# Weights of the feed-forward part loaded as pairs of panels, one 2 MB DMA for each pair

## The edit

Panels 51 to 180 are loaded in twos. Each pair takes two slots that lie next to each other in memory, has rows of 16 KB for each partition, and is one DMA of 2 MB from a second array `w_twos`, laid out on the host so that the row of both panels is contiguous. The last two panels stay single. There are ten pairs of slots (20 slots; slot 21 is no longer used from panel 51 on), taken in the order of their latest use: (17, 18), (19, 14), (20, 15), (8, 9), and so on. A pair is issued when both its slots are free: it waits for the later of the two products, and, where one of its slots is loaded for the first time (slots 14 and 15), for `oa_mm` too. TensorE waits once for each pair.

```diff
--- before.py
+++ after.py
@@ -88,6 +88,8 @@
 FREED = HIS + 2
 HIGH_SLOTS = [RING + EXTRA + 1 + i for i in range(FREED)]
 N_HIGH = FIRST + RING
+PAIR_SPOTS = [(2 * i, 2 * i + 1) for i in range(RING // 2)] + [
+    (HIGH_SLOTS[0], HIGH_SLOTS[1]), (HIGH_SLOTS[2], RING + 2), (HIGH_SLOTS[3], RING + 3), (RING + 1, RING)]
 X_SEMS = 4
 
 
@@ -121,6 +123,16 @@
     return n // 5 if n < FIRST else n - FIRST + KL
 
 
+def is_paired(n):
+
+    return N_GU <= n < N_ALL - 2
+
+
+def leads(n):
+
+    return n - (n - N_GU) % 2 if is_paired(n) else n
+
+
 def places():
 
     place = [n % RING for n in range(N_HIGH)]
@@ -128,21 +140,33 @@
     place += [after[i % len(after)] for i in range(N_MORE - N_HIGH)]
     ring = [after[(N_MORE - N_HIGH + i) % len(after)] for i in range(len(after))]
     cycle = [RING, RING + 1] + ring[:BETWEEN] + list(range(RING + 2, RING + EXTRA)) + ring[BETWEEN:]
-    place += [cycle[i % len(cycle)] for i in range(N_ALL - N_MORE - 1)]
+    place += [cycle[i % len(cycle)] for i in range(N_GU - N_MORE - 1)]
     place.insert(N_ONCE, RING + EXTRA)
+    latest = {p: n for n, p in enumerate(place)}
+    twos = sorted(PAIR_SPOTS, key=lambda two: max(latest.get(p, 0) for p in two))
+    for n in range(N_GU, N_ALL, 2):
+        place += twos[(n - N_GU) // 2 % len(twos)]
     latest, before = {}, []
     for n, p in enumerate(place):
         before.append(latest.get(p))
         latest[p] = n
+    for n in range(N_GU, N_ALL - 2, 2):
+        known = [b for b in before[n:n + 2] if b is not None]
+        before[n] = max(known) if known else None
     return place, before
 
 
 PLACE, BEFORE = places()
 
 
+def before_all(n):
+
+    return all(PLACE[m] in PLACE[0:n] for m in (n, n + 1))
+
+
 def landings(n):
 
-    return PLACE[0:n + 1].count(PLACE[n])
+    return sum(PLACE[leads(m)] == PLACE[leads(n)] and (not is_paired(m) or leads(m) == m) for m in range(leads(n) + 1))
 
 
 def two_pi_pieces():
@@ -205,7 +229,7 @@
     return np.tile(m, (2, 1))
 
 
-def build(nc, x_t, x_own_in, positions, small_in, matrices_in, mask_in, buckets, rel_bias, w_first, w_stream, out):
+def build(nc, x_t, x_own_in, positions, small_in, matrices_in, mask_in, buckets, rel_bias, w_first, w_stream, w_twos, out):
     ctx = ExitStack()
     with ctx:
         base = nc.sbuf_base + 31 & ~31
@@ -231,6 +255,7 @@
         spots = ([8 * i for i in range(RING)] + [A + kb for kb in (72, 64, 0, 16, 40)]
                  + [HI0 + 8 * i for i in range(HIS)] + [A + 8, A + 24])
         raw = [sb(f"raw{i}", kb, [P, 2048]) for i, kb in enumerate(spots)]
+        wide = {two[0]: sb(f"wide{two[0]}", spots[two[0]], [P, 4096]) for two in PAIR_SPOTS}
         low = [sb(f"low{i}", kb, [P, 2048], F32R) for i, kb in enumerate(spots[:RING])]
         high = [sb(f"high{i}", HI0 + 8 * i, [P, 2048], F32R) for i in range(HIS)]
 
@@ -348,6 +373,9 @@
             return high[k % HIS]
 
         def quarter_of(n, c):
+            if is_paired(n):
+                at_ = 2048 * (n - leads(n)) + 512 * c
+                return wide[PLACE[leads(n)]][:, at_:at_ + 512]
             return raw[PLACE[n]][:, 512 * c:512 * c + 512]
 
 
@@ -394,8 +422,13 @@
         @block.sync
         def _(sync):
             def load(n):
+                if leads(n) != n:
+                    return
                 if BEFORE[n] is not None:
                     sync.wait_ge(used, BEFORE[n] + 1)
+                    if is_paired(n) and not before_all(n):
+
+                        sync.wait_ge(E["oa_mm"], KL)
                 elif n in range(N_HIGH, N_HIGH + FREED):
 
                     sync.wait_ge(used, FIRST)
@@ -412,7 +445,10 @@
                 elif n > N_MORE:
 
                     sync.wait_ge(E["oa_mm"], KL)
-                if n == N_ALL - 1:
+                if is_paired(n):
+                    if leads(n) == n:
+                        sync.dma_start(wide[PLACE[n]][:, :], w_twos[(n - N_GU) // 2]).then_inc(w_in[PLACE[n]], 16)
+                elif n == N_ALL - 1:
                     for half in range(2):
                         columns = slice(1024 * half, 1024 * half + 1024)
                         sync.dma_start(raw[PLACE[n]][:, columns], w_stream[stream_no(n), :, columns]
@@ -1093,7 +1129,8 @@
         def _(pe):
             def product(n, dst, st, k0, first, last):
 
-                pe.wait_ge(w_in[PLACE[n]], 16 * landings(n))
+                if leads(n) == n:
+                    pe.wait_ge(w_in[PLACE[n]], 16 * landings(n))
                 for c in range(4):
                     if c == 2 and n == N_ALL - 1:
                         pe.wait_ge(tail_in, 16)
@@ -1458,6 +1495,9 @@
         wo[0:WO_EARLY], panels(ukv[:, :, NOPE:].reshape(LORA, -1), LORA), wo[WO_EARLY:],
         np.concatenate([gate, up], axis=1).reshape(-1, P, 2048), panels(a["w_down"][0], DFF)])
 
+    twos = w_stream[stream_no(N_GU):stream_no(N_ALL - 2)].reshape(-1, 2, P, 2048).transpose(0, 2, 1, 3)
+    w_twos = twos.reshape(-1, P, 4096)
+
     sinks = np.repeat(a["sinks"][0].reshape(S_PAIRS, 2).T, T, axis=0)
     small = np.concatenate([a[n][0].reshape(-1, P).T for n in (
         "g_mix_pre", "g_mix_post", "g_ffn_pre", "g_ffn_post", "g_ckv", "g_cq")]
@@ -1466,7 +1506,7 @@
     nc = bacc.Bacc("TRN2", target_bir_lowering=False, num_devices=1, dynamic_dma_scratch_size=1024)
     shared = {"small": np.ascontiguousarray(small), "matrices": fixed_matrices(), "buckets": bucket_rows(),
               "rel_bias": np.ascontiguousarray(a["rel_bias"]), "w_first": w_first,
-              "w_stream": np.ascontiguousarray(w_stream)}
+              "w_stream": np.ascontiguousarray(w_stream), "w_twos": np.ascontiguousarray(w_twos)}
     maps = []
     for core in range(CORES):
         tokens = token_order(core)
@@ -1479,6 +1519,6 @@
          for n, v in maps[0].items()}
     out = nc.dram_tensor("y_t", (P, KD, T), F32, kind="ExternalOutput").ap()
     build(nc, d["x_t"], d["x_own"], d["positions"], d["small"], d["matrices"], d["mask"], d["buckets"], d["rel_bias"],
-          d["w_first"], d["w_stream"], out)
+          d["w_first"], d["w_stream"], d["w_twos"], out)
     r = run_bass_kernel_spmd(nc, maps, core_ids=list(range(CORES)))
     return np.concatenate([r.results[c]["y_t"].transpose(2, 1, 0).reshape(T, D) for c in range(CORES)])[None]
```

## The program it belongs to

```python
def reference(x, positions, ..., w_o, g_mix_post, g_ffn_pre, w_gate, w_up, w_down, g_ffn_post):
    h = rms_norm(x, g_mix_pre)
    proj = h @ w_in
    ...                                   # latent attention and sliding-window attention
    mix = jnp.concatenate([out_a, out_b], axis=-1) @ w_o
    x = x + rms_norm(mix, g_mix_post)
    h = rms_norm(x, g_ffn_pre)
    ff = (jax.nn.silu(h @ w_gate) * (h @ w_up)) @ w_down
    return x + rms_norm(ff, g_ffn_post)
```

## Where the time went without the edit

| | before |
|---|---|
| time, median of 3 runs | 597.47 us (596.82 to 600.6) |
| the profiled execution's own time | 598.43 us |
| its span, slowest core (core 0) | 596.6 us |
| the spans of all cores | 584.2 to 596.6 us |
| PE busy | 497.2 us (83%) |
| DMA moved | 189.30 MB, 317 GB/s over the span |
| weight panels, time from issue to landing | 1024.0 KB each, median 32.2 us |
| chain of waits, shares | PE 54%, DMA 40% |

### One profiled run, no edit

How to read it: one execution, slowest core, us unless ns; L and a number is a source line. 1 busy time by engine, 2 the same in 40 slices (tenths; PEclk the granted TensorE clock), 3 DMA queues, 4 the chain that set the end, 5 groups by cost and what they waited for, 6 DMA issues and landing times.

```text
span 596.6 us, 5483 instructions; the slowest of 8 cores (584.2 to 596.6 us)
## 1 busy us (share of the span) xinstructions
PE 497.2 (83%) x2280; PEld 229.9 (39%) x2280; DVE 108.6 (18%) x216; ACT 103.7 (17%) x209; POOL 60.6 (10%) x78
## 2 busy tenths in 40 slices
PE   4999999999999979999999975767757676566663
PEld 3787775354345445444344421212212122121222
DVE  4599514335310040000000000000000000000003
ACT  5536405162212210101110100100000010000000
POOL 3367501010000030000000000000000000000001
PEclk9888889999999979988888899999999999999997
DMA  8999999997399999999999999999999999999971
GB/s 193 331 323 327 309 336 329 348 343 274 108 288 338 346 343 348 345 320 343 348 348 342 350 328 337 344 345 352 342 331 344 341 345 343 349 330 338 348 255 39
DMA packets 31157, 189.30 MB, mean 317 GB/s; under 512 B 3563, under 2 KB 4892, under 8 KB 9884
## 3 DMA queue, kind: packets, MB, share of 16 engines
q1 hardware_dynamic: 29468, 187.19, 92.8%
q10 hardware_dynamic: 1664, 1.76, 1.2%
HBM read 188.40 MB, written 0.54 MB: 317 GB/s over the span
## 4 chain that ended last, share of the span: by engine, by line
PE 54%; DMA 40%; DVE 2%; ACT 2%; issue 1%; POOL 0%; SPq 0%; DVEq 0%
PE bank L383 53%; DMA raw<-w_stream 39%; DMA raw<-w_first 1%; ACT c_rows L536 0%; PE bank L1246 0%; DVE yg L1086 0%; PE bank L1293 0%; PE bank L1163 0%; ACT sp L639 0%; POOL sp L495 0%; PE bank L1217 0%; ACT sq L535 0%; DVE n_y L820 0%; ACT q_rows L535 0%; PE bank L1196 0%
## 5 line engine op out<-in xcount | busy, mean ns | idle before, releaser
L383 PE MATMUL bank<-raw,x_g 128*64 128x512 f32 x704 | 171.5, 633 | 36.2 <-DMA raw<-w_stream 32.1
L383 PE MATMUL bank<-raw,hid 128*64 128x512 f32 x352 | 85.0, 604 | 43.8 <-DMA raw<-w_stream 43.6
L383 PEld LDWEIGHTS bank<-raw,x_g 128*64 128x64 f32 x704 | 49.8, 143 | 147.2 <-issue 98.2
L383 PEld LDWEIGHTS bank<-raw,hid 128*64 128x64 f32 x352 | 22.5, 136 | 100.9 <-DMA raw<-w_stream 51.4
L1055 DVE TENSOR_TENSOR gu<-bank,r_ffn 128x512 f32<-128x512 f32 x11 | 7.6, 692 | 214.2 <-PE bank L383 214.2
L383 PE MATMUL bank<-high,x_hi 128*128 128x512 f32 (+1 forms) x80 | 33.7, 422 | 8.5 <-DVE low L815 8.5
L383 PE MATMUL bank<-low,x_hi 128*128 128x512 f32 (+1 forms) x80 | 32.9, 411 | 0.0
L383 PE MATMUL bank<-high,x_lo 128*128 128x512 f32 (+1 forms) x80 | 32.8, 410 | 0.0
L383 PE MATMUL bank<-raw,mix 128*64 128x512 f32 x128 | 30.9, 620 | 0.5 <-ACT mix L535 0.5
L502 POOL TENSOR_TENSOR hid<-gu,act_h 128x256 f32<-128x256 f32 x11 | 8.0, 728 | 227.5 <-ACT act_h L754 227.5
L535 ACT ACTIVATE g_rows<-bank 128x512 f32<-128x512 f32 x11 | 6.6, 598 | 111.0 <-PE bank L383 111.0
(11 more groups left out here) (209 smaller groups left out, 449.4 us busy)
## 6 DMA issues: line engine op xcount, KB each, us to landing
raw<-w_stream SPq DMA_DIRECT2D x166, 1024.0 KB, 32.2
raw<-w_first SPq DMA_DIRECT2D x16, 416.0 KB, 13.4
x_raw<-x_t SPq DMA_DIRECT2D x16, 256.0 KB, 12.2
raw<-w_stream SPq DMA_DIRECT2D x2, 512.0 KB, 29.8
sp<-band_row ACTq DMA_DIRECT2D x2, 384.0 KB, 25.2
x_own<-x_own ACTq DMA_DIRECT2D x1, 512.0 KB, 3.9
matrices<-matrices SPq DMA_DIRECT2D x1, 352.0 KB, 14.9
pos_i<-positions SPq DMA_DIRECT2D x1, 256.0 KB, 11.2
```

What stands on the lines that cost most here:

```text
L383: return nc.tensor.matmul(out_, lhs, rhs, start=first, stop=last)
```

## Expected

The weight stream was taken to bound the kernel where the change acts, its DMA engines fully busy from 176 us on. Sum: 597.5 + 9.5 (pause) - 2 (longer rows) = 605 us, range 597 to 611.

## On the chip

Slower: a run takes 1.6% more time than it did.

| | before | after |
|---|---|---|
| time, median | 597.5 us (596.57 to 600.6, 10 runs) | 606.65 us (605.03 to 621.26, 8 runs) |
| ratio, with its 95% interval | | 1.0163 [1.0137, 1.019] |
| spans of the profiled cores | 584.2 to 596.6 us | 594.7 to 603.2 us |
| mean span of the eight cores | 590.7 us | 599.9 us |

The kernel became 1.6% slower, clear of the noise. In some executions one half of a chip shows a lower clock and takes some per cent longer: the ratios leave these out, and the last two runs, on a chip where cores 0 to 3 were like that nearly always, are read by cores 4 to 7 alone, in the executions in which those were not.

A forecast was written before the change was run, and what follows sets the result against it.

The forecast's parts named there:

- the main mechanism: Weight loads: SP stops before panels 53 and 54, the DMA queue idles, lost stream time returns one for one.
- the cost of restarting the stream: Weight stream after the idle stretch ending about 187.5 us: starting again costs perhaps 1 us.
- the gain of longer rows: Remaining 400 us of the stream: rows twice as long, half as many DMAs, gain 0 to 1%, -2 us.
- the tail: End of the kernel: pairing hardly touches it, as the last two panels stay single; no term in the sum.
- The pause: Weight queue from about 178.6 to 187.5 us: idle stretch plus starting again, +9.5 us.
- The empty stretch itself: DMA queue idle some 9 us to about 187.5 us: 2.95 MB lost, 8.6 us at the later rate.
- The basis for the estimate: First 100 us: short rows still moved about 325 GB/s, so longer rows were put at 0 to 1%.
- the prediction's 3.05: Panel DMAs in the stream: about 3.05 us for a panel with engines fully busy at 341 GB/s.
- The counter-case of the prediction: Remaining 400 us: 16 KB rows lift the stream 4% to 355 GB/s, saving 16 us, ending about 591 us; over 1% faster 0.09.

The follow-up runs named there:

- the last two runs: Pairs only from panel 57 on, each loaded by two 1 MB DMAs, and the changed kernel again: 587.3 and 597.1 us, against 586.5 us for the kernel before.

## Looking back

### Why the prediction was right

It was right in the direction, the main mechanism and nearly in the size: +7.5 us forecast, 605 us, and +9.15 us measured, 606.65 us. Two sizes were too small, the cost of restarting the stream and the gain of longer rows, and the tail was put at nothing.

The main cause is a pause of the weight stream at 176 to 187 us. The pairs of slots are taken in an order in which the second pair, panels 53 and 54, needs a slot that lies where the attention still keeps c_rows. The queue that issues all weight loads in order therefore stops there until the products with c_rows are done at 186 us, with four panels of 1 MB issued ahead of the wait instead of eight. The DMA share between 176 and 187 us fell from 1.01 to 0.21. Since the DMA engines are full from then to the end of the stream, before and after (share 0.98 to 1.00 on core 0), the lost bytes are paid for one for one. Two runs show that this is the cause and that nothing else in the change is needed: with the first six panels left single and all later ones in pairs, the pause was gone and the time was that of the kernel before, ratio 0.9997 [0.9977, 1.0017]; with this one wait added to the kernel before, without any pair, it took 1.021 [1.0185, 1.0235] of it.

Term by term, on the chip of the measured times, with the means of the eight cores:

- **The pause, forecast +9.5 us, was nearer +11.0 us.** From 163 to 250 us the cores moved 335.8 GB/s on average before and 292.6 after; 43.2 GB/s over 87 us are 3.76 MB, 11.0 us at 341 GB/s. The empty stretch itself, put at 8.6 us, came as forecast: from 163 to 187 us the cores lost 3.03 MB in the mean, 8.9 us (on core 0, 163 to 176 us were untouched, 252 beside 255 GB/s, and 11 us at 85 instead of 331 GB/s are 2.7 MB). The step that was too small is the restart: it was put at about 1 us, a size that no row had given, and measured 2.2 us, as the mean fell from 346.1 to 334.4 GB/s from 187 to 250 us (0.74 MB; on core 0 from 347 to 326 GB/s, 3.9 us). On core 0 SP issued again at 186.6 us, nothing moved before 188 us, and from 196 to 210 us the engines were 0.93 to 1.02 busy at only 287 to 311 GB/s; why a busy stream was slower there stays open.
- **Longer rows and fewer DMAs, forecast -2 us, gave -2.4 us.** From 250 to 560 us the mean rose from 340.8 to 343.4 GB/s; 2.6 GB/s over 310 us are 0.8 MB. That fits the argument that engines without gaps leave only a small cost for each row to save: halving the panels' rows and DMAs gave 0.8%, and which of the two it was is not separated. The basis for the estimate, some 325 GB/s with short rows in the first 100 us, holds only from 15 us on (326 GB/s; 306 over all 100 us). The Trainium skill (HBM Reference, Specifications) puts a core's share of the memory's rate at about 358 GB/s when both cores of a pair stream. The traces agree in that no core's steady rate lay above it, with 341 GB/s before and 343 after. An estimate from that figure is that 5% at most was left to win (358 / 341). The Trainium skill (DMA: Bandwidth & Descriptors, Measured) gives, for a core alone and loads issued from GpSimd, 341 GB/s for one transfer of 1 MB and 425 GB/s for 16 MB. Here, with some 10 panels queued (an estimate: 32.2 us from issue to landing, 3.07 us for a panel at 341 GB/s; the prediction's 3.05 enters no term), going from 1 to 2 MB moved the steady rate by 0.8% only.
- **The tail, forecast as hardly touched, cost about +0.6 us.** The last two panels stay single, but the pair ahead of them lands as one, so TensorE had four panels left (7.11 us) where two were left before (3.68 us). Part of this overlaps with the landing of the last panels: from the last window of 1 us in which the DMA engines were at least half busy with the stream to the end of the span it took 15.3 us before and 15.9 us after, as the mean of the cores; with other bounds than half the difference lies between 0.3 and 1.3 us. On two of the eight cores a lower TensorE clock is in it: there the last 32 products took 8.46 and 8.62 us instead of 7.11.

The sum, 11.0 - 2.4 + 0.6, is 9.2 us; the mean span of the eight cores rose by 9.2 us, from 590.7 to 599.9. With the tail so loosely measured, the agreement to a tenth is luck. Against the forecast, the pause was 1.5 us and the tail 0.6 us more, and the gain made up 0.4 us of that.

The counter-case of the prediction, 16 KB rows that lift the stream to 355 GB/s, did not occur: no core of any run averaged above 345 GB/s from 250 to 560 us.

On one chip three variants ran beside the kernel before. With the pairs' slots and waits but DMAs of 1 MB the kernel took 1.0252 [1.022, 1.0283] of it, and with the wait alone 1.021, both more than the change's 1.0163. Their traces put the pause at the same price: from 163 to 250 us the cores moved 290.0 GB/s with the wait alone and 333.8 with pairs but without the pause, 3.81 MB or 11.2 us at 341 GB/s. What these two slower kernels lack is the faster stream of the 2 MB DMAs: from 250 to 560 us 339.1 and 339.5 GB/s against 342.4 with 2 MB pairs, about 1 MB or 2.6 to 3.0 us. On cores 4 to 7 of another chip the change itself took 1.018.

What stays open is why, with the pause removed, the faster stream did not show in the time, which was within 0.2% of the kernel before. The later tail takes a part of it back; the kernel before was not traced on that chip, so its steady rate there is not known.

### What to carry to other kernels

Where one queue issues a stream in order, look for the first load that waits for something slow, and count the bytes issued ahead of it: they must last as long as the wait does. A merged load waits for the latest of what its parts waited for, so merging moves such waits earlier in the queue; order the slots so that a late one comes late. On DMA engines that were already busy all the time, larger DMAs earned less here (2.4 us) than one gap cost (11.0 us).

### What the runs showed of the hardware

TensorE's granted clock went along with the pattern of its waits. In the part that waits for the stream, 350 to 575 us on core 0, it was 1.00 before (2.4 GHz throughout) and 0.92 after, and 0.92 too with pairs from 57 on and no pause; with single panels and the pause it was 0.99. With single panels TensorE ran 1.94 us for 8 products, and none of its 64 waits for a panel in this part, before, was longer than 1.95 us. With pairs it ran 3.65 us for 16 products, and after 18 of its 30 waits for a pair were longer than 2 us, the longest 3.77 us. Core 0 before and then after (start us, us, what, idle us ahead of it and what ended it):

```profile
481.51 1.94 PE L383 MATMUL bank<-raw,hid 128*64 128x512 f32 x8 [1.68 <-DMA raw<-w_stream]
```
```profile
479.53 5.35 PE L411 MATMUL bank<-wide,hid 128*64 128x512 f32 x16 [2.67 <-DMA wide<-w_twos]
...
491.81 3.65 PE L411 MATMUL bank<-wide,hid 128*64 128x512 f32 x16 [2.83 <-DMA wide<-w_twos]
```

After the first of these two waits the 16 products took 5.35 us, after the second, no shorter one, 3.65 us: a longer wait went with a lower clock often, not each time. The mean product with hid was 604 ns on core 0 before; on the cores after it was longer, 640 ns on core 0 and 667 ns on core 6, the slowest:

```profile
L411 PE MATMUL bank<-wide,hid 128*64 128x512 f32 x336 | 87.3, 667 | 34.4 <-DMA wide<-w_twos 34.4
```

This is a row of the page after (busy us, mean ns, idle us ahead of it and what ended it). While the stream runs this costs nothing that shows, because TensorE still waits 34.4 us for weights in this group. At the very end it does cost. Core 6 after, the chain and two windows:

```profile
580.55 3.07 another core or an unknown queue
...
583.66 8.46 PE bank L411 x32
```
```profile
584.00:585.00 1.00, 1.00 (x4) 0.24 (x2) 0.00 (x0) 0.00 (x0) 0.00 (x0) 0.50 0.74 303
...
588.00:589.00 1.00, 1.00 (x8) 0.35 (x6) 0.00 (x0) 0.00 (x0) 0.00 (x0) 1.00 0.01 4
```

After a wait of 3.07 us the clock was 0.50 (1.2 GHz) until some way into 586 to 587 us, and the last 32 products took 8.46 us; on core 7, after a wait of 2.40 us, they took 8.62 us. On core 0 they followed a wait of 3.21 us at 1.00 and took 7.11 us.
